# Decoder layer on one core: paired roots in the last norm, an earlier load of the third expert's gate weights, and a reordered routing stage

## The diff under test

Three places change. In the final norm, ScalarE squares two tiles and then makes their two roots with one pair of activations, and VectorE works out the variance and the refinement of two tiles at a time before it scales both. On the DMA queue, the load of the third expert's gate weights (`load_gu(2, 2)`) is asked for right behind the last norm's gain and no longer behind the gather. In the routing stage the two gate instructions of VectorE go behind `member`; TensorE ranks before it counts; VectorE makes `first_hot` before it works out the number of rounds; `place_high` gets a place of its own apart from `xT`; and ScalarE and VectorE take the first half of expert 0's rows out of PSUM once TensorE has finished that half, ahead of the second. A new semaphore, `first_half_done`, marks that.

```diff
-        place_hot, place_low, place_high = (part(front, ...) ... for _ in range(3))
+        place_hot, place_low, _, place_high = (part(front, ...) ... for _ in range(4))
...
             sp.dma_start(gain_row[:, :], gain_final.partition_broadcast(P)).then_inc(gain_in, 16)
+            load_gu(2, 2)
             sp.wait_ge(gathered[SETS - 2], 16)
-            load_gu(2, 2)
             load_down(2, 2)
...
             pe.wait_ge(member_ready, 1)
-            (4 matmuls of the count, then_inc(counted, 1))
             for t in range(TILES):
                 for s in range(t + 1):
                     mm = pe.matmul(bank[3][:, t * EXPERTS:(t + 1) * EXPERTS], ...)
             mm.then_inc(ranked, 1)
+            (4 matmuls of the count, then_inc(counted, 1))
...
-            first_rows(0, FIRST_CUT)
+            first_rows(0, FIRST_CUT).then_inc(first_half_done, 1)
...
             def evac_xT(it, b):
-                act.wait_ge(xT_done, it * SETS + b + 1)
+                very_first = isinstance(it, int) and it * SETS + b == 0
+                if very_first:
+                    act.wait_ge(first_half_done, 1)
+                else:
+                    act.wait_ge(xT_done, it * SETS + b + 1)
                 act.activation(xT[:, b % 2, :, :], xT_chunks(0, WHOLE), ACT.Copy).then_inc(xT_split, 1)
                 act.activation(xT_high[:, b % 2, 0:4 - WHOLE, :], xT_chunks(WHOLE, 4), ACT.Copy).then_inc(xT_split, 1)
+                if very_first:
+                    act.wait_ge(xT_done, 1)
                 act.activation(xT_high[:, b % 2, 4 - WHOLE:, :], xT_chunks(4, KC), ACT.Copy).then_inc(xT_split, 1)
...
-            for t in range(TILES):
-                square_x(t)
-                last_root(t)
+            for n in range(2):
+                square_x(2 * n)
+                square_x(2 * n + 1)
+                root(var[:, 2 * n:2 * n + 2], rs[:, 2 * n:2 * n + 2], lambda: act.wait_ge(root_in, 12 + n), root_ready)
...
             best(TILES)
-            dve.wait_ge(gate_out, TILES)
-            own.step(dve.reciprocal(gsm[:, 3, :], gsm[:, 1, :]))
-            dve.tensor_tensor(gsm[:, 0, :], ...).then_inc(gate_in, 1)
...
             dve.tensor_tensor(member[:, :, :], ...).then_inc(member_ready, 1)
+            dve.wait_ge(gate_out, TILES)
+            own.step(dve.reciprocal(gsm[:, 3, :], gsm[:, 1, :]))
+            dve.tensor_tensor(gsm[:, 0, :], ...).then_inc(gate_in, 1)
+
+            dve.wait_ge(ranked, 1)
+            (first_rank, then first_hot: then_inc(first_hot_ready, 1))
             dve.wait_ge(counted, 1)
             (4 instructions for turns_i: then_inc(turns_ready, 1))
-
-            dve.wait_ge(ranked, 1)
-            (first_rank, then first_hot: then_inc(first_hot_ready, 1))
...
+            split_xT_low(0, 0, (0,))
             split_gu_low(0, 0, 0)
-            split_xT_low(0, 0)
+            split_xT_low(0, 0, (1,))
...
+            def last_roots(n):
+                tiles = slice(2 * n, 2 * n + 2)
+                dve.wait_ge(sq2_done, 4 * n + 4)
+                for t in range(2 * n, 2 * n + 2):
+                    if t in SUM_TILES:
+                        own.step(dve.tensor_tensor(ss[:, t:t + 1], ss[:, t:t + 1], ss_half[:, t:t + 1], ALU.add))
+                variance(var[:, tiles], ss[:, tiles], D)
+                dve.wait_ge(root_in, 12 + n)
+                refine(var[:, tiles], rs[:, tiles], nt[:, tiles])
...
-            for t in range(TILES):
-                finish(t)
+            for n in range(2):
+                last_roots(n)
+                finish(2 * n)
+                finish(2 * n + 1)
```

More of the change, by code:

```diff
@@ L237, in decoder_layer @@
         first_hot = front[:, 2 * D - TILES * P:2 * D].rearrange("p (t s) -> p t s", t=TILES)
-        place_hot, place_low, place_high = (part(front, TOPK * TILES * COLS // 2).bitcast(BF16)
-                                            .rearrange("p (n s) -> p n s", n=TOPK * TILES) for _ in range(3))
+        place_hot, place_low, _, place_high = (part(front, TOPK * TILES * COLS // 2).bitcast(BF16)
+                                            .rearrange("p (n s) -> p n s", n=TOPK * TILES) for _ in range(4))
         y_high, y_low = (set2_low[:, i * FOLD * D:(i + 1) * FOLD * D].rearrange("p (j d) -> p j d", j=FOLD) for i in range(2))
@@ L275, in decoder_layer @@
         member_ready, ranked, counted = sem("member_ready"), sem("ranked"), sem("counted")
-        first_hot_ready = sem("first_hot_ready")
+        first_hot_ready, first_half_done = sem("first_hot_ready"), sem("first_half_done")
         hot_ready, slots_done, slots_ready, turns_ready = sem("hot_ready"), sem("slots_done"), sem("slots_ready"), sem("turns_ready")
@@ L772, in _ @@
             for t in range(TILES):
-                mm = pe.matmul(bank[4][0:1, 0:EXPERTS], ones_b[:, 0:1], member[:, t, :], start=(t == 0), stop=(t == TILES - 1))
-            mm.then_inc(counted, 1)
-            for t in range(TILES):
                 for s in range(t + 1):
@@ L779, in _ @@
             mm.then_inc(ranked, 1)
+            for t in range(TILES):
+                mm = pe.matmul(bank[4][0:1, 0:EXPERTS], ones_b[:, 0:1], member[:, t, :], start=(t == 0), stop=(t == TILES - 1))
+            mm.then_inc(counted, 1)
             XT, GU, AT, Y = bank[0:2], bank[2:4], bank[4], bank[5:7]
@@ L1209, in square_x @@
                                    accum_out=total[:, t:t + 1]).then_inc(sq2_done, 1)
-            def last_root(t):
-                root(var[:, t:t + 1], rs[:, t:t + 1], lambda: act.wait_ge(root_in, 12 + t), root_ready)
-            for t in range(TILES):
-                square_x(t)
-                last_root(t)
+            for n in range(2):
+                square_x(2 * n)
+                square_x(2 * n + 1)
+                root(var[:, 2 * n:2 * n + 2], rs[:, 2 * n:2 * n + 2], lambda: act.wait_ge(root_in, 12 + n), root_ready)
         @block.vector
@@ L1508, in _ @@
             best(TILES)
-            dve.wait_ge(gate_out, TILES)
-            own.step(dve.reciprocal(gsm[:, 3, :], gsm[:, 1, :]))
-            dve.tensor_tensor(gsm[:, 0, :], top[:, TILES:2 * TILES, 1], top[:, TILES:2 * TILES, 0], ALU.subtract).then_inc(gate_in, 1)
             for k in range(TOPK):
@@ L1520, in _ @@
             dve.tensor_tensor(member[:, :, :], chosen[:, 0, :, :], chosen[:, 1, :, :], ALU.add).then_inc(member_ready, 1)
+            dve.wait_ge(gate_out, TILES)
+            own.step(dve.reciprocal(gsm[:, 3, :], gsm[:, 1, :]))
+            dve.tensor_tensor(gsm[:, 0, :], top[:, TILES:2 * TILES, 1], top[:, TILES:2 * TILES, 0], ALU.subtract).then_inc(gate_in, 1)
+            dve.wait_ge(ranked, 1)
+            own.step(dve.scalar_tensor_tensor(out=first_rank[:, :], in0=bank[3][:, 0:TILES * EXPERTS].rearrange("p (t e) -> p t e", t=TILES)[:, :, 0],
+                                              scalar=1.0, in1=member[:, :, 0], op0=ALU.add, op1=ALU.mult))
+            dve.tensor_tensor(first_hot, iota[:, 1:P + 1].unsqueeze(1).to_broadcast([P, TILES, P]),
+                              first_rank[:, :].unsqueeze(2).to_broadcast([P, TILES, P]), ALU.is_equal).then_inc(first_hot_ready, 1)
             dve.wait_ge(counted, 1)
@@ L1526, in _ @@
             dve.tensor_scalar(turns_i[:, 1:2], turns_i[:, 0:1], 1, None, ALU.subtract).then_inc(turns_ready, 1)
-            dve.wait_ge(ranked, 1)
-            own.step(dve.scalar_tensor_tensor(out=first_rank[:, :], in0=bank[3][:, 0:TILES * EXPERTS].rearrange("p (t e) -> p t e", t=TILES)[:, :, 0],
-                                              scalar=1.0, in1=member[:, :, 0], op0=ALU.add, op1=ALU.mult))
-            dve.tensor_tensor(first_hot, iota[:, 1:P + 1].unsqueeze(1).to_broadcast([P, TILES, P]),
-                              first_rank[:, :].unsqueeze(2).to_broadcast([P, TILES, P]), ALU.is_equal).then_inc(first_hot_ready, 1)
             own.step(dve.tensor_tensor(rank_scr[:, :, :, :],
@@ L1592, in split_actT_low, with split_xT_low @@
                                   actT_high[:, b % 2, :, :].bitcast(F32), ALU.subtract).then_inc(actT_ready, 1)
-            def split_xT_low(it, b):
-                for half, (lo, hi) in enumerate(((WHOLE, 4), (4, KC))):
+            def split_xT_low(it, b, halves=(0, 1)):
+                for half in halves:
+                    lo, hi = ((WHOLE, 4), (4, KC))[half]
                     dve.wait_ge(xT_split, it * (3 * SETS) + (3 * b + 2 + half))
@@ L1682, in add_fold @@
                     dve.tensor_tensor(x_rows[:, t, cols], sum_bank(t, half)[:, :], x_rows[:, t, cols], ALU.add).then_inc(x2_ready, 1)
-            def finish(t):
[L1686 to L1691, removed]
+            def last_roots(n):
[7 more added lines that the diff above has]
+                refine(var[:, tiles], rs[:, tiles], nt[:, tiles])
+            def finish(t):
                 if t not in SUM_TILES:
```

## What the kernel has to compute

```python
def rms_norm(x, g):
    y = xf * lax.rsqrt(jnp.mean(xf * xf, axis=-1, keepdims=True) + NORM_EPS)
    return y * g
...
x = mixer_sublayer(x, ...)
x = x + hierarchical_moe(rms_norm(x, ln2_g[l]), ...)
# top-1 of 4 groups, then top-2 of the 4 experts inside it; per expert:
#   act = silu(h @ gate) * (h @ up) * combine ;  y += act @ down
...
return rms_norm(x, final_norm_g)
```

## Where the time went without the edit

| what | value |
|---|---|
| median of 3 runs | 499.62 us (499.16 to 500.38) |
| the profiled execution | 498.41 us, span 496.7 us |
| mean granted TensorE clock | 0.992 of full speed |
| TensorE busy | 469.9 us, 95% |
| VectorE busy | 345.9 us, 70% |
| ScalarE busy | 277.8 us, 56% |
| GpSimd busy | 98.9 us, 20% |
| chain that ended last, by engine | PE 69%, DVE 15%, DMA 5%, issue 5%, ACT 4% |

### One profiled run, no edit

One profiled execution on the slowest core, in us unless ns is written; L12 is line 12 of the kernel. 1 busy time (PEld: TensorE's weight loads), 2 busy tenths in 40 slices (PEclk: granted clock), 3 DMA queues, 4 the chain that ended last, 5 costly groups with the idle time before them and its releaser, 6 DMA issues.

```text
span 496.7 us, 7389 instructions
## 1 busy us (share of the span) xinstructions
PE 469.9 (95%) x2366; PEld 356.5 (72%) x2366; DVE 345.9 (70%) x744; ACT 277.8 (56%) x552; POOL 98.9 (20%) x141
## 2 busy tenths in 40 slices
PE   7798999999999999999999997899999999999990
PEld 7776676767777777777787886677777777777760
DVE  3847484747475754757643678888897798698795
ACT  4524545454536366865820444675976877678432
POOL 3020000000000000010200001416675555554100
PEclk9999999999999999999999999999999999999996
DMA  7159121212111111720000675897999999962534
GB/s 291 29 175 362 64 70 50 69 51 73 52 65 62 56 65 41 285 96 1 2 0 1 253 245 226 296 377 273 422 424 427 418 373 399 371 259 102 233 127 169
DMA packets 18388, 91.34 MB, mean 184 GB/s; under 512 B 6593, under 2 KB 6721, under 8 KB 13568
## 3 DMA queue, kind: packets, MB, share of 16 engines
q1 hardware_dynamic: 13552, 83.47, 44.2%
q0 software_dynamic: 4816, 7.61, 4.2%
HBM read 89.23 MB, written 15.73 MB: 211 GB/s over the span
## 4 chain that ended last, share of the span: by engine, by line
PE 69%; DVE 15%; DMA 5%; issue 5%; ACT 4%; SPq 0%; DVEq 0%; POOL 0%; ACTq 0%
PE bank L561 24%; PE bank L826 3%; PE bank L587 3%; PE bank L685 3%; PE bank L687 3%; PE bank L686 3%; PE bank L598 3%; PE bank L608 3%; PE bank L833 3%; PE bank L831 3%; PE bank L832 3%; PE bank L854 2%; PE bank L858 2%; PE bank L856 2%; DMA set<-w_expert 2%
## 5 line engine op out<-in xcount | busy, mean ns | idle before, releaser
L982 ACT ACTIVATE attn<-attn,neg_max 128x128 f32<-128x128 f32 (+3 forms) x48 | 26.6, 558 | 54.5 <-DVE neg_max L1290 54.5
L561 PE MATMUL bank<-hT_high,w_qv_high 128*128 128x512 f32 x128 | 52.1, 407 | 1.1 <-DVE hT_low L1257 0.7
L561 PE MATMUL bank<-hT_low,w_qv_high 128*128 128x512 f32 x128 | 50.2, 392 | 0.0
L561 PE MATMUL bank<-hT_high,w_qv_low 128*128 128x512 f32 x128 | 50.0, 390 | 0.0
L1580 DVE TENSOR_TENSOR set_low<-set,gu_high 128x1024 fp32r<-128x1024 f32 x36 | 43.0, 1221 | 5.0 <-ACT gu_high L1126 3.3
L478 POOL TENSOR_SCALAR_AFFINE_SELECT wide<-wide 128x128 f32<-128x128 f32 x8 | 4.0, 516 | 184.8 <-ACT wide L1053 184.8
L1126 ACT ACTIVATE gu_high<-set 128x1024 fp32r<-128x1024 f32 x36 | 36.8, 1059 | 6.2 <-DMA set<-w_expert 3.4
L831 PE MATMUL bank<-gu_high,xT_high 128*128 128x512 f32 x96 | 38.8, 404 | 0.0
L832 PE MATMUL bank<-gu_high,xT_low 128*128 128x512 f32 x96 | 37.4, 389 | 0.0
L1290 DVE CUSTOM_DVE_ANT_0 attn<-bank,attn 128x128 f32<-128x128 f32 (+3 forms) x48 | 21.9, 488 | 16.2 <-issue 15.6
L1359 DVE SCALAR_TENSOR_TENSOR x_rows<-bank,mix_root,x_rows 128x512 f32<-128x512 f32 x24 | 17.9, 750 | 18.2 <-PE bank L687 18.0
(11 more groups left out here) (274 smaller groups left out, 1209.4 us busy)
## 6 DMA issues: line engine op xcount, KB each, us to landing
set<-w_expert SPq DMA_DIRECT2D x12, 2048.0 KB, 26.7
w_raw<-w_qkv SPq DMA_DIRECT2D x24, 512.0 KB, 3.5
set<-w_expert SPq DMA_DIRECT2D x12, 1024.0 KB, 27.4
attn<-w_expert SPq DMA_DIRECT2D x4, 2048.0 KB, 26.4
mixer_w<-w_out SPq DMA_DIRECT2D x1, 4096.0 KB, 14.1
attn<-w_expert SPq DMA_DIRECT2D x4, 1024.0 KB, 21.5
set<-y_dram SPq DMA_DIRECT2D x4, 1024.0 KB, 8.5
x_rows<-x SPq DMA_DIRECT2D x4, 512.0 KB, 6.0
```

What stands on the lines that cost most here:

```text
L561: mm = pe.matmul(dst[:, :], w_split[w][of_w][:, c, :], hT[of_h][:, c, :], start=(c + k == 0), stop=(c == KC - 1 and k == 2))
L982: act.activation(prob[:, u % 4, 0:w], prob[:, u % 4, 0:w], ACT.Exp, bias=neg_max[:, u:u + 1], scale=-1.0, accum_out=den[:, u:u + 1]).then_ ...
```

## Measured

The edit saved 0.88% of the run time.

| what | before | after |
|---|---|---|
| median of 6 runs each | 499.39 us | 495.84 us |
| span of the profiled execution | 496.7 us | 494.2 us |
| TensorE busy | 469.9 us | 473.5 us |
| VectorE busy | 345.9 us | 343.2 us |

The ratio is 0.9912, 95% interval 0.9886 to 0.9937: faster by 3.55 us, inside the range that was given. All ratios are of fast runs only: one run of the early copy alone (506.77 us), two of the full change's second comparison (502.58 and 503.42 us) and one of the kernel before (507.74 us) are slow ones and left out of them, while the medians hold every run.

What follows compares the result with a forecast made beforehand. Bounds: VectorE's serial work in the final norm, TensorE's wait for expert 0's and gathered rows, and the third expert's gate weights. 2.7 + 0.5 + 0.6 = 3.8 us, so 499.6 becomes 495.8 us, range 494.4 to 497.4 us.

Steps and rivals of the forecast that it cites:

- The first term: Final norm: with two tiles to a root, VectorE's serial chain shortens; gain 2.7 us.
- the other two: Start of the experts, 0.5 us from the routing stage; third expert's gate weights loaded earlier, 0.6 us.
- two of four serial stretches of 1.50 us: Final norm: two of VectorE's four 1.50 us stretches from variance to scaling go when tiles share a root.
- waiting for the second tile's squares: Final norm: the first pair must wait for the second tile's squares, about 0.15 us more than before.
- the closer stores: End of the final norm: the last two stores come closer together; given nothing.
- the step that failed: Start of the experts: TensorE starts up to 1.1 us earlier, then needs expert 1's gathered rows; 0.5 us counted for the stage.
- the wait that hung on this load: Third expert's gate weights: TensorE idled 0.58 us at 336.19 for what hung on them; 0.6 us counted as gain.
- The risk named for the other side: Gathers beside the earlier 2 MB load could land 5 us late, time about 502 us; chance of slower 0.03.

Runs made afterwards that it cites:

- the full change's second comparison: The kernel after, unchanged, timed again in turns with the kernel before, beside kernels with parts of the change: median 497.22 us, ratio 0.9930 (0.9894 to 0.9967).

## Looking back

### Why the prediction came out, and which of its steps did not

The time came as forecast: 495.84 us against 495.8 us, and a gain of 3.55 us against 3.8 us. The sum was 2.7 us for the final norm, 0.5 us for the routing stage and 0.6 us for the early load. The first term was right; the other two were not what happened, and that they still add up to about the right number is luck.

**The main cause is the paired roots of the final norm.** The prediction took two of four serial stretches of 1.50 us away, less 0.15 us for waiting for the second tile's squares, and gave the closer stores no price. These terms give 2.85 us; it counted 2.7 us without naming the rest. The final norm, from the addition of the last tiles' rows to the end, took 16.65 us before and 13.92 us after, 2.73 us less. In the two traces the four stretches took 6.16 us together and their two successors 3.25 us, 2.91 us less, and the first began 0.25 us later, not 0.15 us. With the paired roots alone the final norm took 13.99 us, and in the traces of all other kernels that have them it took 13.9 to 14.0 us. The whole kernel with the paired roots alone took 0.9939 of the time before (0.9912 to 0.9966), which is 3.1 us. Nothing else in the change needs to have gained anything: the full change took 0.9912 in one comparison and 0.9930 in another, and neither can be told from the paired roots alone.

**The routing stage was the step that failed.** The prediction said that TensorE would start expert 0 up to 1.1 us earlier, that it would then wait for expert 1's gathered rows, whose gather would start 0.2 us earlier and take about 5.3 us, and counted 0.5 us. In two executions at full clock, counted from the idle matmuls, TensorE reached expert 0 1.57 us sooner with the full change than with the paired roots alone and waited 1.43 us for the gather. That gather started 0.10 us sooner but took 5.5 us instead of 4.5, and expert 1 started 0.01 us sooner. In the profile after, whose gather took 4.4 us, expert 1 started 0.78 us sooner than before the change, counted from the ranking. So the local gain lies about where it was put, anywhere from 0 to 0.8 us. But it is not what the stage is worth.

**What was missed is a side effect larger than the term.** With the paired roots and the whole reordered routing stage, but the weights loaded behind the gather as before, the kernel took 1.0001 of the time before (0.9972 to 1.0031): the 3 us of the final norm were gone. With only the early copy (the first half of expert 0's rows leaves PSUM while TensorE still picks the second) beside the paired roots it was 1.0001 as well (0.9968 to 1.0034), with only the reordered chain (gate instructions behind the choice, ranks before counts, the one-hot matrix before the number of rounds) 0.9962 (0.9942 to 0.9982). So the early copy carries most of the cost, about 3 us, with 1 to 5 us inside the noise. What goes with it in the traces is a chain of three links. VectorE's splits of the weights run over more of GpSimd's gather instructions: two of them take 1.98 and 1.93 us, where those of the paired roots alone take 1.64 and 0.99 us. The gather for the second round's first expert is thereby issued 0.6 to 1.7 us ahead of the weight loads and no longer 2.0 to 2.5 us (except with the store of the routing weights on ScalarE's queue, where the loads came later), and it took 9.0 us or more in every trace with the early copy and at most 4.9 us in every trace without it. And the second round's first weights land later: with the load behind the gather after 32.8 us in both traces with the early copy, against 28.2, 27.7 and 30.7 us without it; with the early load, and the store of the routing weights in its place, after 28.3 to 28.9 us, against 24.9 us. TensorE waited 3.23 us for them (3.58 us in the kernel with the whole reordering).

That the early copy costs most of these 3 us is shown by the times, and that the gather instructions grow with it by the traces. That the late gather is what delays the weights behind it is argued from the order in the traces; no kernel moved that gather alone. It is not the whole of it: with only the reordered chain the gather was early (4.8 us to land), and still the weights took 30.7 us and TensorE waited 1.31 us. Another thing goes with the late weights. In the three traces with 30.7 and 32.8 us TensorE's clock was at half in the idle matmuls, and in those with 28.2 and 27.7 us it was not. With the early load that made no difference (28.3 us at half clock, 28.6 us at full), so the clock is unlikely to be the cause, but with the load behind the gather this is not tested.

The Trainium skill, SBUF — State Buffer, says in section "Who interferes with whom" that a VectorE instruction with both inputs in SBUF contends with a GpSimd instruction that reads SBUF, and in section "Summary: rules for kernel authors" that the second to issue is blocked until the first is done. The traces agree: the instructions of 1.97 us (311.46) and 1.93 us (313.74) in the profile after began while VectorE subtracted the rounded weights from the weights, both in SBUF (from 311.35 and from 313.59); the first, with VectorE idle, took 1.23 us, and that at 315.97, between two such subtractions, 0.99 us.

**The early load was worth more than 0.6 us, but as a repair.** The prediction counted the wait that hung on this load, 0.58 us. With the load early, the way from expert 2 to expert 3 was 9.63 us in every trace; with the load behind the gather it was 10.50 us before, 9.63 us with the paired roots alone, and 11.13 to 12.12 us in the three kernels with parts of the reordered routing. So the early load takes that wait away where there is one, as forecast in kind. In the full change it is worth 0.7 to 0.9% of the time (0.9912 and 0.9930 with it, 1.0001 without), 3.5 to 4.4 us. That this is so because it takes 2 MB out of the stream that the early copy had delayed is argued, not shown. With the routing stage as it was it took the paired roots from 0.9939 to 0.9924, less than the intervals can tell. So the two parts, forecast at 0.5 and 0.6 us, are about 3 us of loss and 4 us of gain in the full change; their sum came out near the forecast because they cancel.

**The risk named for the other side did not come.** The 2 MB asked for earlier did not hold up the first gathers: expert 1's rows took 4.4 us from their instruction to their landing before and after, and 5.5 us in the second trace of the full change, so it was 1.1 us at most and not 5.

**What stays open.** Each execution differed in the TensorE clock around the ranking. In the profile after it was granted at 0.50 from 295 to 301 us, 1.2 GHz instead of 2.4; until then TensorE had worked on the routing matmuls of 20 columns, as it had in the trace in which the clock stayed at full. The idle matmuls then took 6.64 instead of 3.68 us and held the ranking 1.9 us behind the choice of the experts. Between the ranking and the second round that execution was 1.03 us shorter than before the change, but the paired roots alone were 0.47 us shorter there too, so single traces do not give the worth of the two other parts. With two idle matmuls instead of four there was no hold, but TensorE idled 2.68 us, the clock fell behind that, and the first half of the row picking took 6.47 us instead of 3.81; the time was the same (0.9908, 0.9882 to 0.9933). The kernel after shows both clocks in the same code, once at full and once at half. The Trainium skill, TensorE: Matmul & The Clock Gate, section "What's actually happening", says that the phase of this gate is independent of the kernel's start and differs from run to run, with which the two traces agree.

### What to carry to other kernels

Pair small serial steps of several tiles where the chain alone sets the end; here the local gain could be read off the trace before to 0.1 us. A head start is worth only what the next wait leaves of it. And when an engine's work moves, look at whose instructions it now falls on: here 1.3 us of delay in GpSimd's gather instructions went with about 3 us at the other end of a queue.

### What the runs showed of the hardware

- A store of single 4-byte elements, 4 KB in all, weighs far more than its size. It took 23.8 us to land on SyncE's queue in the kernel before, and the next round's weights behind it 28.2 us. On ScalarE's queue it landed in 13.5 us and the weights in 19.4 us, but a gather beside it took 12.3 instead of 5.2 us. The Trainium skill, DMA: Bandwidth & Descriptors, section "Rules for kernel authors", says that a strided last dimension becomes one descriptor for each element, with which the 992 packets of the trace for 1024 elements agree. The same section of the Trainium skill says that spreading DMAs over the issuing engines gives no bandwidth, and the slow gather agrees with that.
- At the end of the first round's loads the transfers sank to 28 GB/s for four microseconds (334 to 338 us in the profile after), with weights still to move. With the store on ScalarE's queue there was no such dip: 433 GB/s from 328 to 342 us. So the dip goes with the store's place ahead of the weights in SyncE's queue; what holds the transfers in it, with 8 packets in these four microseconds, is not settled.
- The gather for the second round's first expert landed in 4.6 to 4.9 us where it was issued 2.0 to 2.5 us ahead of the weight loads of SyncE (four traces), and in 9.0 to 11.7 us where it was issued 0.6 to 1.7 us ahead of them (five traces, all with the early copy).
